# Moving the low half of every weight split from VectorE to GpSimd, in a two-layer hybrid decoder kernel

## The chip, the cores and the metric

The kernel runs on one core of a Trainium2 chip. The metric is the device time of one launch, in microseconds (us). PE is TensorE, DVE is VectorE, ACT is ScalarE, POOL is GpSimd and SP is SyncE, which here only issues transfers. These engines run their own instruction streams in order, and wait for each other on semaphores.

## The reference

Two layers of a decoder trunk over 512 tokens of width 1024, in float32. Of a layer:

```python
h = modulate(rmsnorm(x, norm_mix[l]), sh1, sc1)
proj = h @ w_in[l]
(hq, hf, hi, hg, mcq, mckv, mkr, dq, dk, dv, sq, sk, sv, gates) = jnp.split(proj, SPLIT_POINTS, axis=-1)
y_a = hgrn2_mixer(hq, hf, hi, hg, ...)      # gated linear recurrence
y_b = mla_mixer(mcq, mckv, mkr, ...)        # latent attention
y_c = diff_mixer(dq, dk, dv, ...)           # differential attention
y_d = swa_mixer(sq, sk, sv, ...)            # sliding window
branch = jnp.einsum('bsnw,nwd->bsnd', ys, w_branch[l])
merged = jnp.sum(sigmoid(gates) * branch, axis=2)
x = x + gt1 * (merged @ w_out[l])
h2 = modulate(rmsnorm(x, norm_ffn[l]), sh2, sc2)
x = x + gt2 * moe(h2, ...)                  # 16 experts, top 2
```

## The kernel before

**Split products.** The products with `w_in` and `w_out` are made of rounded numbers (fp32r). A weight w is written as high + low: high is w rounded, low is w - high rounded. The activation is split in the same way, and each product is three matmuls: high by high, high by low, low by high (`three`, L718). A weight comes from HBM into one of four slots of `ring` (128 x 2048 float32, 1 MB). ACT writes its high half into one of two buffers of `WH` (`split_high`, L1291, recorded at L1302). DVE subtracts and writes the low half over the slot itself (`split_low`, L1701, recorded at L1710, output `ring_rounded`). PE then waits for `split_ready` (`weights`, L710), and after its last matmul with them it frees the slot and the `WH` buffer. So the split of one weight can run while PE multiplies with the one before it.

There are 39 such weights in a layer: `hf`, `hq`, `hi`, `hg` (two each), `cq`, `ckv`, `gate` 0 to 15, `c` 0 to 5, `d` 0 to 2 and `out` 0 to 3. Nine of them are split in quarters (128 x 512) in the attention sweeps, six in quarters in the hgrn stage, the rest in one piece.

**Order.** Each engine has its program written out by hand. A layer runs through these stages:
- `ada`: the modulation, products with `ada_w` done on DVE (L1688, L1691), then PE adds over partitions (`section`).
- The first norm: DVE writes H for eight feature chunks (L1805), ACT rounds each, DVE writes its low half (L1815).
- `hf`, `hq`, `hi`, `hg`, `cq`, `ckv` on PE; meanwhile DVE and ACT compute decays (L1997 to L2027) in turns, and only then does DVE copy the banks of `hi` 0 out (L1830).
- hgrn: for 4 pairs of heads and 8 levels, DVE makes a decay exponent (L2056), ACT takes abs and exp, POOL multiplies it by q (L2494) and DVE by k (L2087), PE multiplies the two, DVE keeps the masked part (L2073). PE fills in with gate products.
- `SCHEDULE` (L161): norms, `c` and `d` products, the up-projections with gains and rotary on POOL (L2431, L2445 to L2449), and three sweeps over (tile, head) units, MLA, DIFF and SWA. In a unit DVE takes the row maximum (L1844 or L1840, L1847; SWA also L1851), ACT the exponent, PE transposes and multiplies. DIFF also has `combine` on DVE (L1863 to L1870), which reads both probability tiles.
- The merge of the branches, the `out` product, whose activation is split chunk by chunk (ACT L1310, DVE L1673, `acts_low`), and the experts.

`AFTER`, `IN_SWEEP`, `AFTER_SWEEP` and `strewn` say behind which step or unit of ACT's and DVE's programs a split stands.

Of the kernel before, what the change touches and what calls it, by code (L numbers as in the profile page):

```python
# [25 lines left out]
SLOT = 2048  # L26
# [184 lines left out]


def quarters(per, starts):

    at = {}
    for n, key in starts.items():
        for q in range(4):
            at.setdefault(n + q // per, []).append((key, q))
    return at
# [34 lines left out]
def build(nc, a, out, rate):  # L254

    with ExitStack() as ctx:
# [1032 lines left out]
        def _(eng):  # L1289
# [125 lines left out]
            def sweep(s):  # L1415
                for n in range(s.units + 1):
                    if n < s.units:
                        exps(s, n)
                    if n >= 1:
                        gates(s.kind, n - 1, s.units)  # L1420
                        b, k = 2 + (n - 1) % 2, len(s.blocks(n - 1))
                        eng.wait_ge(filled[b], p.next(filled[b]))
                        act(probsT[(n - 1) % 2][:, 0:k], bank3(b, k, P), ACT.Copy).then_inc(
                            emptied[b], p.gives(emptied[b]))
                    for key, q in IN_SWEEP[s.kind].get(n, ()):
                        split_high(key, q)
                if s.kind in AFTER_SWEEP:
                    split_high(AFTER_SWEEP[s.kind])

# [236 lines left out]
        def _(eng):  # L1666
# [34 lines left out]
            def split_low(key, parts=None):  # L1701


                j = ring_place(l, key)[0]
                i, m = split_place(l, key)
                size, at = split_size(key), 0
                if parts is not None:
                    size, at = SLOT // 4, SLOT // 4 * parts
                eng.wait_ge(high_ready[i], 4 * m + (4 if parts is None else parts + 1))
                ins = v.tensor_tensor(low[j][:, at:at + size], ring[:, j, at:at + size],  # L1710
                                      high[i][:, at:at + size].bitcast(F32), ALU.subtract)
                if parts is None or parts == 3:
                    ins.then_inc(split_ready[i], p.gives(split_ready[i]))

# [178 lines left out]
            def sweep(s):  # L1893
                for n in range(s.units + 2):
                    if n < s.units:
                        rowmax(s, n)
                    for key, q in IN_SWEEP[s.kind].get(n - 1, ()):
                        split_low(key, q)
# [4 lines left out]
                if s.kind in AFTER_SWEEP:  # L1903
                    split_low(AFTER_SWEEP[s.kind])

            def do(step_, i):
# [32 lines left out]
                if (step_, i) in AFTER:  # L1939
                    split_low(AFTER[step_, i])  # L1940

            for l in range(DEPTH):
# [37 lines left out]
                split_low(("hf", 0))  # L1980
# [5 lines left out]
                split_low(("hf", 1))  # L1986
# [12 lines left out]
                split_low(("hq", 1))  # L1999
# [15 lines left out]
                split_low(("hi", 0))  # L2015
# [8 lines left out]
                split_low(("hi", 1))  # L2024
# [13 lines left out]
                even_tiles(lambda t: CM[:, t, 0:256])  # L2038
                split_low(("gate", 0))
                even_tiles(lambda t: CM[:, t, 256:256 + KVR + ROPE], KVR + ROPE)  # L2040
# [35 lines left out]
                low_at = strewn(1)  # L2076
                decay(0)
                for pr in range(4):
                    for j in range(9):
# [36 lines left out]
                        if j:  # L2116
                            for key, q in low_at.get(pr * (LEVELS + 1) + j - 1, ()):
                                split_low(key, q)
                    p.mark(filled[6 + pr % 2])
                for key, q in low_at[NT * (LEVELS + 1)]:  # L2120
                    split_low(key, q)
# [5 lines left out]
                for g in range(2):  # L2127
                    for br in range(NB):
# [30 lines left out]
                        if q == 6:  # L2159
                            split_low(("out", 0))  # L2160
                acts_low(Mc[4:], M_r[4:], act_hi[4:])
                split_low(("out", 1))
                eng.wait_ge(x_back, p.next(x_back, 16))
                for c in range(NC):
# [5 lines left out]
                    if c in (1, 3):  # L2170
                        split_low(("out", 2 + c // 2))
# [183 lines left out]
        def _(eng):  # L2355
            p = Program(eng, "pool", rate)
            for sem in (*added, *qs_ready):
                eng.sem_inc(sem, 1)
# [92 lines left out]
            def do(step_, i):  # L2451
# [20 lines left out]
                elif step_ == "dif_post":  # L2472
                    for t in range(NT):
                        p.mark(handed[t % 2])
                        gains([(heads(y_tok["diff"][:, t], DH), repeat(row("diff_onorm"), DH))])
            eng.wait_ge(tables_ready, p.next(tables_ready, 4))
            p.mark(handed[1])
            for l in range(DEPTH):
# [3 lines left out]

                for pr in range(4):
                    for j in range(9):
# [11 lines left out]
                        else:  # L2496
# [3 lines left out]
                                qin_ready, p.gives(qin_ready))  # L2500
                for st, i in SCHEDULE:
                    do(st, i)

                for g in range(2):
                    for br in range(1, NB):
                        for j in range(4):
# [5 lines left out]
                                added[j % 2], p.gives(added[j % 2]))  # L2512
                p.mark(handed[0], NC // 2)
# [80 lines left out]
```

## Time and profile before

| | |
|---|---|
| median of 3 runs | 2705.16 us (2704.82 to 2709.41) |
| the profiled execution's own time | 2705.16 us |
| its span in the profile | 2703.4 us |
| PE busy | 2298.7 us, 85% |
| DVE busy | 1224.7 us, 45% |
| ACT busy | 844.0 us, 31% |
| POOL busy | 456.9 us, 17% |

A busy share is an average over all stages. What a stage is limited by is read from what its engines waited for in it. Layer 0 fills the first half of the span, and layer 1 repeats it some 1335 us later.

### The profile page before, as it was taken

What the parts mean: (1) busy time and instruction counts of PE and PEld (TensorE: products, weight loads), DVE (VectorE), ACT (ScalarE), POOL (GpSimd) and SP (SyncE); (2) the same over time, 40 slices, a digit from 0 to 9 for tenths busy, and PEclk for the clock granted to TensorE, in tenths of its full rate; (3) what the DMA queues carried; (4) which work ended last, traced back from release to release, by engine and by line L of the source; (5) the groups of instructions that cost most, each with busy time, mean ns of one, the idle gap of its engine ahead of it and who ended that gap; (6) DMA issues with size and microseconds to landing.
All of it is one profiled execution on the core that took longest, in us unless ns stands there. A gap on an engine that the chain in (4) does not pass through costs nothing.

```text
span 2703.4 us, 31949 instructions
## 1 busy us (share of the span) xinstructions
PE 2298.7 (85%) x11806; PEld 1751.3 (65%) x11806; DVE 1224.7 (45%) x2331; ACT 844.0 (31%) x1691; POOL 456.9 (17%) x457
## 2 busy tenths in 40 slices
PE   3998888969898897999759988889698979889996
PEld 2896776866673365776538867778566635567774
DVE  5738855445534432111175486554465344311113
ACT  2424424434440231111124343344344402211111
POOL 1003324020002200113100133320200012011230
PEclk8999888979998897999969998899799989889997
DMA  8222223122226454871162212322231356368502
GB/s 258 80 73 60 78 89 99 48 78 71 71 78 222 160 203 157 302 269 33 65 226 89 79 59 79 109 67 59 67 90 55 109 199 226 151 208 295 176 7 94
DMA packets 202872, 333.66 MB, mean 123 GB/s; under 512 B 31968, under 2 KB 162912, under 8 KB 186464
## 3 DMA queue, kind: packets, MB, share of 16 engines
q1 hardware_dynamic: 179792, 305.33, 33.6%
q0 software_dynamic: 19296, 19.98, 2.3%
q10 hardware_dynamic: 3632, 6.31, 0.6%
q8 instruction: 97, 1.59, 0.2%
q14 instruction: 55, 0.45, 0.1%
HBM read 352.48 MB, written 51.38 MB: 149 GB/s over the span
## 4 chain that ended last, share of the span: by engine, by line
PE 74%; DVE 9%; issue 7%; ACT 3%; DMA 3%; SPq 2%; POOL 1%; ACTq 0%; DVEq 0%; POOLq 0%
PE ps L691 69%; PE ps L689 6%; SPq L550 1%; DVE ring_rounded L1710 1%; DVE spare L1688 1%; DVE ssq L1822 1%; DMA ring<-in_w_branch 1%; POOL Y L2494 1%; DMA M<-h_rows,find_i 1%; DMA ring<-in_ada_w 1%; DVE nmax L1847 1%; ACT WH_rounded L1302 0%; DVE DQK L2073 0%; DMA bias_row<-in_router_bias 0%; DVE ps L1844 0%
## 5 line engine op out<-in xcount | busy, mean ns | idle before, releaser
L691 PE MATMUL ps<-H_rounded,WH_rounded 128*128 128x512 f32 x768 | 309.9, 404 | 0.0
L691 PE MATMUL ps<-WH_rounded,X_rounded 128*128 128x256 f32 (+1 forms) x960 | 282.0, 294 | 29.5 <-issue 29.3
L691 PE MATMUL ps<-X_rounded,WH_rounded 128*128 128x512 f32 x640 | 288.9, 451 | 14.0 <-DVE H_rounded L1815 5.9
L1710 DVE TENSOR_TENSOR ring_rounded<-ring,WH_rounded 128x512 fp32r<-128x512 f32 (+2 forms) x168 | 208.3, 1249 | 182.2 <-ACT WH_rounded L1302 181.6
L691 PE MATMUL ps<-ring_rounded,X_rounded 128*128 128x256 f32 (+1 forms) x960 | 279.1, 291 | 0.0
L691 PE MATMUL ps<-WH_rounded,H_rounded 128*128 128x256 f32 (+1 forms) x960 | 278.6, 290 | 0.0
L691 PE MATMUL ps<-Y,ring 128*128 128x512 f32 x512 | 229.4, 609 | 51.4 <-DMA ring<-in_w_branch 49.5
L691 PE MATMUL ps<-X_rounded,ring_rounded 128*128 128x512 f32 x640 | 254.3, 397 | 0.0
L1302 ACT ACTIVATE WH_rounded<-ring 128x512 fp32r<-128x512 f32 (+2 forms) x168 | 163.5, 983 | 223.7 <-PE ps L691 71.7
L691 PEld LDWEIGHTS ps<-Y,ring 128*128 128x128 f32 x512 | 99.3, 196 | 177.1 <-issue 124.3
L691 PEld LDWEIGHTS ps<-WH_rounded,X_rounded 128*128 128x128 f32 x960 | 193.1, 201 | 31.5 <-issue 31.4
L691 PEld LDWEIGHTS ps<-ring_rounded,X_rounded 128*128 128x128 f32 x960 | 193.0, 201 | 0.6 <-issue 0.5
L691 PEld LDWEIGHTS ps<-WH_rounded,H_rounded 128*128 128x128 f32 x960 | 192.5, 200 | 0.0
L2326 DVE TENSOR_TENSOR SC<-SC,ps 128x256 f32<-128x256 f32 x46 | 19.4, 422 | 357.1 <-ACT SC L1637 357.1
L691 PEld LDWEIGHTS ps<-X_rounded,WH_rounded 128*128 128x128 f32 x640 | 122.4, 191 | 82.2 <-issue 42.5
L2494 POOL TENSOR_TENSOR Y<-M,Y 128x512 f32<-128x512 f32 x56 | 81.1, 1456 | 525.7 <-ACT Y L1556 517.2
L691 PEld LDWEIGHTS ps<-H_rounded,WH_rounded 128*128 128x128 f32 x768 | 147.0, 191 | 32.3 <-issue 6.7
L691 PE MATMUL ps<-Y,M 128*128 128x256 f32 x576 | 133.0, 388 | 14.1 <-ACT M L1629 11.8
L691 PEld LDWEIGHTS ps<-X_rounded,ring_rounded 128*128 128x128 f32 x640 | 122.5, 191 | 28.5
L1688 DVE SCALAR_TENSOR_TENSOR spare<-ring,cact,spare 128x256 f32<-128x256 f32 x280 | 138.7, 562 | 0.0
L691 PE MATMUL ps<-ring,M 128*128 128x256 f32 x576 | 129.1, 381 | 7.1 <-ACT M L1629 7.1
L2511 POOL TENSOR_TENSOR M<-M,SC 128x512 f32<-128x512 f32 x48 | 62.9, 1313 | 410.9 <-DVE SC L2142 410.9
(342 smaller groups left out, 3983.3 us busy)
## 6 DMA issues: line engine op xcount, KB each, us to landing
ring<-in_w_in SPq DMA_DIRECT2D x272, 256.0 KB, 3.9
ring<-in_ada_w SPq DMA_DIRECT2D x192, 256.0 KB, 5.1
ring<-in_w_branch SPq DMA_DIRECT2D x64, 256.0 KB, 5.3
Y<-in_moe_w_gate SPq DMA_DIRECT2D x16, 1024.0 KB, 6.6
ring<-in_moe_w_up SPq DMA_DIRECT2D x16, 1024.0 KB, 5.2
gate_logits<-CM SPq DMA_DIRECT2D x44, 256.0 KB, 2.4
DVt<-gate_logits SPq DMA_DIRECT2D x8, 1024.0 KB, 7.5
SQKV<-gate_logits SPq DMA_DIRECT2D x8, 1024.0 KB, 8.5
```

Source lines behind the costliest of these rows:

```text
L550: eng.dma_start(dst, src).then_inc(slot_loaded[j], p.gives(slot_loaded[j], 16))
L689: ins = nc.tensor.transpose(o, lhsT, rhs)
L691: ins = nc.tensor.matmul(o, lhsT, rhs, start=start, stop=stop)
L1302: act(high[i][:, at:at + size], ring[:, j, at:at + size], ACT.Copy).then_inc(high_ready[i], p.gives(high_ready[i], 4 if parts is None else 1))
L1688: ins = v.scalar_tensor_tensor(out=part[i], in0=w[i][:, k], scalar=cact[:, k:k + 1], in1=part[i], op0=ALU.mult, op1=ALU.add)
L1710: ins = v.tensor_tensor(low[j][:, at:at + size], ring[:, j, at:at + size], high[i][:, at:at + size].bitcast(F32), ALU.subtract)
L1822: v.tensor_reduce(ssq[:, 0:n], tmp, AX, ALU.add).then_inc(sums_ready, p.gives(sums_ready))
L1847: red = v.tensor_reduce(nmax[:, n % 2, i:i + 1], bank(b, w), AX, ALU.max, negate=True)
L2326: v.tensor_tensor(hidden[i], gated[i], ps[:, 4 + i, FF:2 * FF], ALU.mult).then_inc(hidden_ready[i], p.gives(hidden_ready[i]))
L2494: eng.tensor_tensor(hgQs[i], hgQ[:, pr], hgE[i], ALU.mult).then_inc(qs_ready[i], p.gives(qs_ready[i]))
L2511: eng.tensor_tensor(m, m, SC[:, j], ALU.add).then_inc(added[j % 2], p.gives(added[j % 2]))
```

## The change

All of `split_low` goes from DVE's program to POOL's. The instruction is the same, a subtraction with two inputs in SBUF. In POOL's program the pieces stand behind the gains and rotary steps of the same place; `c` 5 and `gate` 5 stand after the second and the fourth up-projection instead of after `turn` 0 and 2. In the sweeps the nine weights are no longer cut in quarters: ACT's high half and POOL's low half are one instruction each, after one unit. The quarters of the hgrn stage stay, on POOL directly behind its multiplication by q. ACT's program stays otherwise as it was, and PE's and SP's are not touched.

```diff
-IN_SWEEP = {"mla": quarters(1, {2: ("gate", 6), 18: ("d", 0)}),
-            "diff": quarters(2, {4: ("gate", 9), 7: ("gate", 10), 10: ("gate", 11), 13: ("gate", 12)}),
-            "swa": quarters(1, {1: ("gate", 13), 9: ("gate", 14), 17: ("gate", 15)})}
+AFTER_UNIT = {"mla": {6: ("gate", 6), 18: ("d", 0)},
+              "diff": {4: ("gate", 9), 7: ("gate", 10), 10: ("gate", 11), 13: ("gate", 12)},
+              "swa": {1: ("gate", 13), 9: ("gate", 14), 17: ("gate", 15)}}
+LOW_AFTER = dict(AFTER)
+LOW_AFTER["up", 1], LOW_AFTER["up", 3] = LOW_AFTER.pop(("turn", 0)), LOW_AFTER.pop(("turn", 2))
...
                 # ACT, in a sweep
-                    for key, q in IN_SWEEP[s.kind].get(n, ()):
-                        split_high(key, q)
+                    if n in AFTER_UNIT[s.kind]:
+                        split_high(AFTER_UNIT[s.kind][n])
...
-            def split_low(key, parts=None):              # on DVE
-                ins = v.tensor_tensor(low[j][:, at:at + size], ring[:, j, at:at + size],
-                                      high[i][:, at:at + size].bitcast(F32), ALU.subtract)
...
-                    for key, q in IN_SWEEP[s.kind].get(n - 1, ()):
-                        split_low(key, q)
...
-                if (step_, i) in AFTER:
-                    split_low(AFTER[step_, i])
...
-                split_low(("hf", 0))
-                split_low(("hf", 1))
-                    if c == 1:
-                        split_low(("hq", 0))
-                split_low(("hq", 1))
-                split_low(("hi", 0))
-                split_low(("hi", 1))
-                    split_low(("hg", u))
-                split_low(("cq", 0))
-                split_low(("ckv", 0))
-                split_low(("gate", 0))
...
+            def split_low(key, parts=None):              # on POOL
+                eng.wait_ge(high_ready[i], 4 * m + (4 if parts is None else parts + 1))
+                ins = eng.tensor_tensor(low[j][:, at:at + size], ring[:, j, at:at + size],
+                                        high[i][:, at:at + size].bitcast(F32), ALU.subtract)
...
+                elif step_ == "sweep":
+                    for n in sorted(AFTER_UNIT[i.kind]):
+                        split_low(AFTER_UNIT[i.kind][n])
+                    if i.kind in AFTER_SWEEP:
+                        split_low(AFTER_SWEEP[i.kind])
+                if (step_, i) in LOW_AFTER:
+                    split_low(LOW_AFTER[step_, i])
...
+                for u in range(2):
+                    split_low(("hf", u))
+                for key in SPLITS[2:SPLITS.index(("gate", 1))]:
+                    split_low(key)
+                low_at = strewn(1)
...
                             eng.tensor_tensor(hgQin[pr % 2], hgQ[:, pr], hgE[i], ALU.mult).then_inc(
                                 qin_ready, p.gives(qin_ready))
+                        for key, q in low_at.get(pr * (LEVELS + 1) + j - 1, ()):
+                            split_low(key, q)
...
                     for br in range(1, NB):
+                        if (g, br) == (1, 3):
+                            split_low(("out", 0))
...
+                for u in range(1, 4):
+                    split_low(("out", u))
```

## Rows read from the trace of the kernel before

**Rows 1.** The page: busy time of each engine, share of the span, instructions.
```profile
PE 2298.7 (85%) x11806; PEld 1751.3 (65%) x11806; DVE 1224.7 (45%) x2331; ACT 844.0 (31%) x1691; POOL 456.9 (17%) x457
```

**Rows 2.** The page: the chain that ended last, by line.
```profile
PE ps L691 69%; PE ps L689 6%; SPq L550 1%; DVE ring_rounded L1710 1%; DVE spare L1688 1%; DVE ssq L1822 1%; DMA ring<-in_w_branch 1%; POOL Y L2494 1%; DMA M<-h_rows,find_i 1%; DMA ring<-in_ada_w 1%; DVE nmax L1847 1%; ACT WH_rounded L1302 0%; DVE DQK L2073 0%; DMA bias_row<-in_router_bias 0%; DVE ps L1844 0%
```

**Rows 3.** Groups by line: count, busy us, mean ns, idle before.
```profile
L1710 DVE TENSOR_TENSOR ring_rounded<-ring,WH_rounded 128x512 fp32r<-128x512 f32 (+2 forms) x168 | 208.3, 1249 | 182.2 <-ACT WH_rounded L1302 181.6
L2511 POOL TENSOR_TENSOR M<-M,SC 128x512 f32<-128x512 f32 x48 | 62.9, 1313 | 410.9 <-DVE SC L2142 410.9
L2494 POOL TENSOR_TENSOR Y<-M,Y 128x512 f32<-128x512 f32 x56 | 81.1, 1456 | 525.7 <-ACT Y L1556 517.2 <-PE ps L691 8.5
L2431 POOL TENSOR_TENSOR CM<-CM,rows 128x1024 f32<-128x1024 f32 x2 | 4.8, 2404 | 45.0 <-DVE CM L1824 45.0
```

**Rows 4.** Timeline, DVE and POOL side by side, 190 to 881 us: start, duration.
```profile
190.56 1.38 POOL L2494 TENSOR_TENSOR Y<-M,Y 128x512 f32<-128x512 f32 x1 [174.92 <-ACT Y L1556]
190.73 1.76 DVE L2087 TENSOR_TENSOR Y<-Y 128x512 f32<-128x512 f32 x1
195.19 0.69 DVE L2087 TENSOR_TENSOR Y<-Y 128x512 f32<-128x512 f32 x1
...
396.06 2.29 DVE L1710 TENSOR_TENSOR ring_rounded<-ring,WH_rounded 128x2048 fp32r<-128x2048 f32 x1
396.09 3.97 POOL L2431 TENSOR_TENSOR SQKV<-SQKV,rows 128x768 f32<-128x768 f32 x1 [24.92 <-DVE SQKV L1824]
...
822.12 1.68 DVE L1691 TENSOR_SCALAR spare<-ring,cact 128x256 f32<-128x256 f32 x2
822.39 1.26 POOL L2511 TENSOR_TENSOR M<-M,SC 128x512 f32<-128x512 f32 x1 [109.72 <-DVE SC L2142]
...
880.40 0.61 DVE L1691 TENSOR_SCALAR spare<-ring,cact 128x256 f32<-128x256 f32 x2
```

**Rows 5.** Timeline of the first norm, 61 to 69 us.
```profile
61.91 2.29 DVE L1710 TENSOR_TENSOR ring_rounded<-ring,WH_rounded 128x2048 fp32r<-128x2048 f32 x1 [1.03 <-ACT WH_rounded L1302]
62.96 1.91 ACT L1302 ACTIVATE WH_rounded<-ring 128x2048 fp32r<-128x2048 f32 x1 [1.08 <-DMA ring<-in_w_in]
...
68.35 1.42 DVE L1805 SCALAR_TENSOR_TENSOR H<-X,gain,SC 128x512 f32<-128x512 f32 x2
```

**Rows 6.** Timeline of the decays, 109 to 130 us.
```profile
109.59 1.90 ACT L1302 ACTIVATE WH_rounded<-ring 128x2048 fp32r<-128x2048 f32 x1
111.68 1.67 DVE L2013 TENSOR_SCALAR Y<-M,lbc 128x512 f32<-128x512 f32 x4
...
119.33 2.74 DVE L2020 SCALAR_TENSOR_TENSOR M<-M,lbc,Y 128x512 f32<-128x512 f32 x4 [0.56 <-ACT Y L1525]
...
124.32 5.15 DVE L2027 TENSOR_TENSOR_SCAN M<-ones,M 128x128 f32<-128x128 f32 x16
...
129.50 0.76 DVE L1830 COPY TM<-ps 128x256 f32<-128x256 f32 x2
```

**Rows 7.** The chain in order of time, 125 to 190 us: start, duration.
```profile
130.03 56.98 PE ps L691 x480
```

**Rows 8.** Busy time by window, the hgrn stage: PE, PEld, DVE, ACT, POOL, clock.
```profile
190.00:325.00 135.00, 115.58 (x863) 89.99 (x864) 113.97 (x173) 58.94 (x106) 46.38 (x32) 0.96 0.22 67
```

**Rows 9.** Timeline of a DIFF unit, 631 to 641 us.
```profile
631.79 1.14 ACT L1302 ACTIVATE WH_rounded<-ring 128x512 fp32r<-128x512 f32 x2
...
635.40 0.35 DVE L1868 TENSOR_SCALAR SC<-SC,dr 128x256 f32<-128x256 f32 x1
...
636.33 0.44 PE L689 MATMUL ps<-ident,SC 128*128 128x128 f32 x2 [0.27 <-DVE SC L1870]
...
640.33 0.50 PE L691 MATMUL ps<-X_rounded,WH_rounded 128*128 128x512 f32 x1 [1.12 <-DVE ring_rounded L1710]
```

**Rows 10.** Timeline at the start of the `out` product, 947 to 952 us.
```profile
947.69 1.79 POOL L2511 TENSOR_TENSOR M<-M,SC 128x512 f32<-128x512 f32 x1 [2.17 <-DVE SC L2142]
948.24 2.99 DVE L1673 TENSOR_TENSOR M_rounded<-M,H_rounded 128x512 fp32r<-128x512 f32 x3
```

More of the change, by code:

```diff
@@ L210 @@
          ("d", 0): ("d", 2), ("d", 1): ("gate", 7), ("d", 2): ("gate", 8)}
[L213 to L219, printed above, removed]
-IN_SWEEP = {"mla": quarters(1, {2: ("gate", 6), 18: ("d", 0)}),
-            "diff": quarters(2, {4: ("gate", 9), 7: ("gate", 10), 10: ("gate", 11), 13: ("gate", 12)}),
-            "swa": quarters(1, {1: ("gate", 13), 9: ("gate", 14), 17: ("gate", 15)})}
+AFTER_UNIT = {"mla": {6: ("gate", 6), 18: ("d", 0)},
+              "diff": {4: ("gate", 9), 7: ("gate", 10), 10: ("gate", 11), 13: ("gate", 12)},
+              "swa": {1: ("gate", 13), 9: ("gate", 14), 17: ("gate", 15)}}
 AFTER_SWEEP = {"mla": ("d", 1)}
+LOW_AFTER = dict(AFTER)
+LOW_AFTER["up", 1], LOW_AFTER["up", 3] = LOW_AFTER.pop(("turn", 0)), LOW_AFTER.pop(("turn", 2))
 MERGE_BANKS = (0, 1, 5)
@@ L1902, in sweep @@
                         tile_out(s, s.tile(n - 2))
-                if s.kind in AFTER_SWEEP:
-                    split_low(AFTER_SWEEP[s.kind])
             def do(step_, i):
@@ L2034, in _ @@
                     even_tiles(lambda t: TM[:, t, u * 256:(u + 1) * 256])
-                    split_low(("hg", u))
-                split_low(("cq", 0))
-                split_low(("ckv", 0))
-                even_tiles(lambda t: CM[:, t, 0:256])
-                split_low(("gate", 0))
-                even_tiles(lambda t: CM[:, t, 256:256 + KVR + ROPE], KVR + ROPE)
+                for at, n in ((0, 256), (256, KVR + ROPE)):
+                    even_tiles(lambda t: CM[:, t, at:at + n], n)
                 eng.wait_ge(k_ready, p.next(k_ready))
@@ L2074, in keep @@
                             emptied[b], p.gives(emptied[b]))
-                low_at = strewn(1)
                 decay(0)
@@ L2115, in _ @@
                                     eng.wait_ge(vector_step, p.given(vector_step))
-                        if j:
-                            for key, q in low_at.get(pr * (LEVELS + 1) + j - 1, ()):
-                                split_low(key, q)
                     p.mark(filled[6 + pr % 2])
-                for key, q in low_at[NT * (LEVELS + 1)]:
-                    split_low(key, q)
                 for st, i in SCHEDULE:
@@ L2158, in _ @@
                             acts_low(Mc[0:4], M_r[0:4], act_hi[0:4])
-                        if q == 6:
-                            split_low(("out", 0))
                 acts_low(Mc[4:], M_r[4:], act_hi[4:])
-                split_low(("out", 1))
                 eng.wait_ge(x_back, p.next(x_back, 16))
@@ L2169, in _ @@
                         handed[i], p.gives(handed[i]))
-                    if c in (1, 3):
-                        split_low(("out", 2 + c // 2))
                 eng.wait_ge(handed[2], p.next(handed[2]))
@@ L2356, in _ @@
             p = Program(eng, "pool", rate)
+            def split_low(key, parts=None):
+                j = ring_place(l, key)[0]
+                i, m = split_place(l, key)
+                size, at = split_size(key), 0
+                if parts is not None:
+                    size, at = SLOT // 4, SLOT // 4 * parts
+                eng.wait_ge(high_ready[i], 4 * m + (4 if parts is None else parts + 1))
+                ins = eng.tensor_tensor(low[j][:, at:at + size], ring[:, j, at:at + size],
+                                        high[i][:, at:at + size].bitcast(F32), ALU.subtract)
+                if parts is None or parts == 3:
+                    ins.then_inc(split_ready[i], p.gives(split_ready[i]))
             for sem in (*added, *qs_ready):
@@ L2500, in _ @@
                                 qin_ready, p.gives(qin_ready))
+                        for key, q in low_at.get(pr * (LEVELS + 1) + j - 1, ()):
+                            split_low(key, q)
+                for key, q in low_at[NT * (LEVELS + 1)]:
+                    split_low(key, q)
                 for st, i in SCHEDULE:
```

8 lines of the change are left out of this document (removed).

## The prediction

> **What bounds the kernel now.** I read the page first: PE is busy 85% of the span, DVE 45%, POOL 17% [rows 1]. By these shares the change looks free: 208.3 us of work leave an engine with 45% for one with 17% [rows 1, 3]. The chain of work that ended last says how little of it can be won: PE has three quarters of it, the low half of the split on DVE only 1% [rows 2]. One per cent of the 2703.4 us span, at most 1.5% with rounding, is 27 to 40 us. That is the ceiling of the gain from taking it off DVE. Then I read the groups by line for the price on POOL, and the timeline stage by stage for what stands beside each split, above all for what DVE and POOL do to each other.
>
> **The price of a piece.** On DVE a whole split takes 2.29 us [rows 4 to 6]. POOL's trace has no subtraction of 2048 elements and none that writes fp32r. Its nearest rows are additions and products of 512 elements, mean 1.31 and 1.46 us, and one of 1024, 2.40 us [rows 3]. So 512 further elements cost 2.40 - 1.31 = 1.09 us, and 2048 cost 1.31 + 3 x 1.09 = 4.6 us; four times the dearer row is 5.8 us. The rows differ by length as the first sum has it, I take 4.6 us. A quarter costs 1.3 us on POOL. The Trainium skill (GPSIMD Engine Reference, section 3.1) has 4497 ns for such an addition of 2048 on GpSimd against 2293 ns on VectorE; with it each of the splits on the path below would be 0.1 us shorter, some 2 us in the sum.
>
> **What a piece on POOL does to DVE.** This decides the case. A POOL product runs from 190.56 for 1.38 us, and a DVE product that starts at 190.73 takes 1.76 us; the same line takes 0.69 us with POOL idle [rows 4]. DVE lost 1.07 us, nearly the whole of POOL's rest. The other way round, DVE's split from 396.06 holds back a POOL gain that takes 3.97 us [rows 4], and a gain of 768 elements alone costs by the slope above about 1.9 us. So two instructions that both read two operands from SBUF run one after the other, and the second waits out the first. DVE's TENSOR_SCALAR has one SBUF operand and is held up too: two of L1691 take 1.68 us beside POOL's addition of 1.26 us, and 0.61 us alone [rows 4]. About 0.2 us of a POOL instruction is free for DVE. A whole split on POOL therefore holds such a DVE instruction up for as much as 4.4 us, where the split on DVE itself took 2.29 us. The Trainium skill has this as a rule (SBUF — State Buffer, section "Who interferes with whom"): a VectorE instruction with two SBUF inputs, or in a two-port mode, and a GpSimd instruction that reads SBUF exclude each other for the whole instruction. The trace agrees, within that 0.2 us. By the rule in full each hold-up below would be 0.2 us longer, some 3 us in all.
>
> I go through a layer and ask in each place what is just behind the split on DVE. What follows holds for both layers.
>
> *First norm.* Now: the split of `hf` 0 at 61.91, H at 68.35 [rows 5]. After: POOL does `hf` 0 from 61.9 to 66.5, and `hf` 1, whose high half is ready at 62.96 + 1.91 = 64.9, to 71.1. H reads X and SC, both in SBUF, so it starts at 71.1: +2.8 us. PE waits for these chunks. The 2.29 us that the split takes from DVE here are won in front of the same block and lost in it.
>
> *Decays.* ACT ends the high half of `hi` 0 at 109.59 + 1.90 = 111.5, DVE's L2013 would start at 111.68 [rows 6]. POOL takes its turn first and holds until 116.0: +4.3 us for DVE and for ACT, which goes on from there. Then `hi` 1: L2020, 2.74 us, now ends at 119.33 + 2.74 + 4.3 = 126.4; POOL's split is due at about 125.4 and ends between 130.0 and 131.0. The scan, 5.15 us, ends at 135.2 to 136.2, now 129.47 [rows 6]. PE starts at 130.03 what follows the copy of 129.50, and is then busy without a break for 56.98 us [rows 6, 7]. There is no slack: +5.7 to +6.7, I take +6.2 us, the 4.3 in it.
>
> *hgrn.* DVE is busy 114.0 of 135 us, PE 115.6 [rows 8]. So at most 19.4 us can be won here. Off DVE go 24 quarters of 0.6 to 0.7 us, some 15 us, and the collisions that they suffer. On POOL come 24 x 1.3 us. In a unit the decay exponent and the product by k take 0.6 us each of time that excludes POOL, and POOL's product and quarter 1.1 each: 3.4 us of a unit's 135 / 36 = 3.75 us. The quarter starts right behind POOL's product, when DVE is about to ask for the next exponent. I take +2 us; -8 if DVE slips in between, +10 if they queue.
>
> *Norms, `c`, `d`, up.* Gain: DVE's split no longer stands in front of POOL's gains, as it did at 396.09, 2 us [rows 4]. Loss: where a split stood on DVE ahead of a reduction and a product by rsq, the reduction runs early, but the product waits for POOL's end, 4.6 instead of 2.29 us after the high half, and the reduction, ACT's step and dispatch hide all but some 0.6 us of it; three places. Late in the up-projections `ada` on DVE meets rotary and `gate` 5 on POOL. I take +2 us (-2 to +6). `hq`, `hg`, `cq`, `ckv`, `gate` 0 I cost at nothing: a weight keeps PE busy for 56.98 / 5 = 11.4 us [rows 7], its successor's halves take 1.9 + 4.6 us, and DVE only copies from PSUM there. Without that cover each would cost 2.3 us.
>
> *DIFF.* ACT's whole high half starts at 631.79 and ends at 633.7, POOL's low half at 638.3. `combine` (L1868 and L1870, now from 635.40, of the two held-up kinds) waits for it and ends, with its 0.9 us, at about 639.1; PE needs it at 636.33 and has no cover, it waits already 0.27 us [rows 9]. +2.8 us. Against it stands PE's wait of 1.12 us for the low half at 640.33 [rows 9], which goes, since 638.3 is early enough. Four weights, +1.7 each: +7 us (+2 if `combine` slips past, +12 at 5.8 us a piece).
>
> *MLA, SWA.* The maxima read PSUM; only SWA's one-column L1851 reads two SBUF operands, and its result is due one unit later. +0.5 us (0 to +4).
>
> *`out`.* POOL's last addition ends at 949.5, `out` 1 follows to 954.1. Of DVE's low halves of the merged chunks, in a row from 948.24 to 951.23 [rows 10], two come after it: 955.3. PE needs them within its first `out` products. +4 us (0 to +5).
>
> **Sum.** 2.8 + 6.2 + 2 + 2 + 7 + 0.5 + 4 = 24.5 us a layer, 49 us in two. The profiled execution has a span of 2703.4 us and took 2705.16 us itself, which is also the median of the three runs. 2705.2 + 49 = 2754 us.
>
> **Rivals.**
> - *Queues everywhere.* The same collisions, with 5.8 us a piece or with the hgrn stage limited by the exclusion (+8 more), the end of up (+4) and the one-column step of SWA (+3): some 15 us more a layer, 2785 us. For it: hgrn's 3.4 of 3.75 us. Against it: the quarters are short, and DVE has 21 us of idle time there.
> - *Faster.* DVE is freed and the exclusion falls into its idle time. One mechanism: DVE's instruction asks just before POOL's, so POOL waits and DVE runs on, as POOL did at 396.09. In the decays the order is decided by 0.2 us (111.5 against 111.68). If POOL always lost, 27 to 40 us are won: 2671 us. It decides when the collisions cost less than 14 to 20 us a layer. Against it: in the first norm and in DIFF the order isn't close.
> - *Nothing to see.* PE's queued work covers half of the hold-ups and the gains cancel the rest: 2705 us. For it, PE has 85% and could be behind in DIFF; against it, the two places where it has no slack [rows 7, 9].
> - *A milder loss.* Only the decays and the first norm cost, (2.8 + 6.2) x 2 = 18 us: 2723 us.
>
> **How the numbers follow.** The forecast has a chance of 0.55, queues everywhere 0.17, the milder loss 0.15, nothing to see 0.05, faster 0.08. A measurement of this kernel tells 0.2% (5.4 us) from no change: faster 0.08, same 0.05, slower 0.87. The range goes from the milder loss down to 2715, and up to the dear pieces, 2805. The likeliest case's own range is 2735 to 2778.
>
> **What would show it.** L2013 starting some 4 us after ACT's high half of `hi` 0, with about 6 us of PE's idle time before `hi` 1; L1805 starting after POOL's second split; L1868 and L1870 stretched to 3 us or more in four DIFF units, and PE waiting for them; DVE busy not down by 208 us but by less, since instructions that wait are recorded longer; POOL's whole split at 4.5 to 4.7 us. Wrong would be: a piece on POOL far from 4.6 us, DVE's instructions keeping their lengths beside it, or PE's gaps closing in the hgrn stage.

## The result and the profile after

The changed kernel takes 2770.66 us (median of 4 runs, 2767.07 to 2778.42); the kernel before, run on the same chips, 2706.76 us (2704.82 to 2709.41). The ratio is 1.024, with a 95% interval of 1.021 to 1.027: slower by 64 us, against a forecast of 49. The profiled execution took 2774.28 us, span 2772.5, 69.1 us over that of before.

The page: busy time of each engine, the chain by line, and the group of the low half on POOL. They answer to [rows 1 to 3].

```profile
PE 2325.6 (84%) x11806; PEld 1768.9 (64%) x11806; DVE 1189.6 (43%) x2163; ACT 837.6 (30%) x1637; POOL 816.6 (29%) x571
PE ps L682 63%; PE ps L680 5%; DVE spare L1679 2%; SPq L541 1%; DVE dr L1842 1%; DVE ssq L1799 1%; DMA ring<-in_ada_w 1%; DMA ring<-in_w_branch 1%; ACT WH_rounded L1293 1%; POOL Y L2470 1%; POOL ring_rounded L2315 1%; DVE SC L1679 1%; DMA M<-h_rows,find_i 1%; DVE nmax L1824 1%; DVE M_rounded L1664 1%
L2315 POOL TENSOR_TENSOR ring_rounded<-ring,WH_rounded 128x2048 fp32r<-128x2048 f32 (+2 forms) x114 | 368.6, 3235 | 766.0 <-ACT WH_rounded L1293 766.0
```

DVE gave up 208.3 us of splits [rows 3] and is busy only 35.1 us less. The other 173 us, net, are its instructions waiting, recorded as longer ones. The chain has gained a line, L1842, which is a product of one column per partition; before, it was too small to be listed. POOL's busy time by shape, whole pieces and quarters:

```profile
L2315 POOL TENSOR_TENSOR ring_rounded<-ring,WH_rounded 128x2048 fp32r<-128x2048 f32 x64 | 295.1, 4613 | 742.8 <-ACT WH_rounded L1293 742.8
L2315 POOL TENSOR_TENSOR ring_rounded<-ring,WH_rounded 128x512 fp32r<-128x512 f32 x48 | 67.6, 1410 | 10.6 <-ACT WH_rounded L1293 10.6
```

A whole piece is 4.61 us: the price was right. Where the time went I read by comparing the start of the same ACT instructions in both traces. What each stage added, layer 0 and layer 1: first norm +2.7 and +6.2; decays +5.6 and +6.1; hgrn -0.8 and 0; norms to up +1 and +1.6; DIFF +12 and +11; SWA +4.6 and +4; the merge +2 and +2; `out` +7.1 and +7.1. The rest is within 2 us; the expert stage, which has no split, moved by -2 to +4 us between traces.

*Decays*, ACT, DVE and POOL (start, duration), answering to [rows 6]:

```profile
113.56 5.96 DVE L1979 TENSOR_SCALAR Y<-M,lbc 128x512 f32<-128x512 f32 x4
...
125.50 7.02 DVE L1985 SCALAR_TENSOR_TENSOR M<-M,lbc,Y 128x512 f32<-128x512 f32 x4 [2.76 <-ACT Y L1516]
132.55 5.16 DVE L1991 TENSOR_TENSOR_SCAN M<-ones,M 128x128 f32<-128x128 f32 x16
...
113.45 4.60 POOL L2315 TENSOR_TENSOR ring_rounded<-ring,WH_rounded 128x2048 fp32r<-128x2048 f32 x1 [7.70 <-ACT WH_rounded L1293]
127.34 4.63 POOL L2315 TENSOR_TENSOR ring_rounded<-ring,WH_rounded 128x2048 fp32r<-128x2048 f32 x1 [9.29 <-ACT WH_rounded L1293]
```

POOL starts 0.11 us ahead of DVE's four TENSOR_SCALARs, which take 5.96 us instead of 1.67: +4.3, as forecast. The next four are caught by the second piece, and take 7.02 instead of 2.74 us. The forecast had the scan behind them wait for that piece; it keeps its 5.16 us, and the delay of the chain is much the same. PE waited 3.16 us here (until 129.22) and then ran at a granted clock of 0.50 for 6 us, but that cost nothing more: the block behind it starts 0.52 us after the copy behind the scan (137.75, 138.27), as before (129.50, 130.03).

*First norm, layer 1.* DVE and POOL:

```profile
1429.29 4.21 DVE L1944 TENSOR_TENSOR neglam<-lams 128x1 f32<-128x1 f32 x1
1433.53 4.42 DVE L1947 TENSOR_TENSOR neglam<-neglam,lic 128x1 f32<-128x1 f32 x1
...
1427.83 10.10 POOL L2315 TENSOR_TENSOR ring_rounded<-ring,WH_rounded 128x2048 fp32r<-128x2048 f32 x2 [57.09 <-ACT WH_rounded L1293]
```

Two one-column instructions, 0.15 and 0.16 us before, wait out a whole piece each; the forecast had looked at layer 0 only.

*DIFF.* DVE and PE in the unit of [rows 9], then busy time by window (PE, PEld, DVE, ACT, POOL, then the granted clock as a share of full speed, the DMA engines' busy share and GB/s), the wait and the 6 us behind it:

```profile
642.72 4.34 DVE L1842 TENSOR_TENSOR dr<-dr,neglam 128x1 f32<-128x1 f32 x1
647.10 0.35 DVE L1845 TENSOR_SCALAR SC<-SC,dr 128x256 f32<-128x256 f32 x1
647.49 0.48 DVE L1847 SCALAR_TENSOR_TENSOR SC<-SC,dr 128x256 f32<-128x256 f32 x1
648.03 0.69 PE L680 MATMUL ps<-ident,SC 128*128 128x128 f32 x2 [3.21 <-DVE SC L1847]
```
```profile
640.00:648.00 8.00, 4.83 (x23) 3.34 (x21) 6.61 (x8) 3.59 (x7) 4.55 (x1) 0.95 0.69 197
648.00:654.00 6.00, 5.97 (x17) 4.32 (x18) 3.11 (x9) 1.41 (x5) 0.00 (x0) 0.50 0.00 0
654.00:656.00 2.00, 2.00 (x13) 1.68 (x12) 0.00 (x0) 0.07 (x1) 0.00 (x0) 0.99 0.03 8
```

PE's wait for `combine` grew from 0.27 to 3.21 us: +2.9, and 2.8 was forecast. The instruction that waited is not one of the two named in the forecast: those keep their 0.35 and 0.48 us, and the one-column product ahead of them takes 4.34 us instead of 0.16 (3.28 to 4.36 in the eight units). What was not forecast is the second window: PE went idle at 2.4 GHz and came back at 1.2 GHz (clock 0.50), and stayed there for 6 us. PE waited so in four units of each layer, 2.91 to 3.21 us each, and in each layer the clock fell behind three of them, in layer 0 for 6, some 3.4 and some 3 us.

*SWA.* One unit of DVE, ACT and PE:

```profile
780.17 4.46 DVE L1828 TENSOR_TENSOR nmax<-nmax,nsink 128x1 f32<-128x1 f32 x1
784.66 0.29 ACT L1399 ACTIVATE esink<-rows,nmax 128x1 f32<-128x1 f32 x1 [4.67 <-DVE nmax L1828]
785.46 0.44 PE L680 MATMUL ps<-ident,SC 128*128 128x128 f32 x2 [2.21 <-ACT SC L1402]
```

Again a product of one column. ACT's exponents wait for it, PE for them, 2.21 us, and 1.6 us after the wait the clock falls too:

```profile
787.10:790.50 3.40, 3.40 (x12) 2.72 (x12) 0.97 (x3) 1.55 (x5) 0.00 (x0) 0.51 0.05 20
```

*`out`.* DVE, POOL and PE, answering to [rows 10], and two windows:

```profile
974.95 7.92 DVE L1664 TENSOR_TENSOR M_rounded<-M,H_rounded 128x512 fp32r<-128x512 f32 x4
976.74 4.97 POOL L2315 TENSOR_TENSOR ring_rounded<-ring,WH_rounded 128x2048 fp32r<-128x2048 f32 x1
982.32 0.79 PE L682 MATMUL ps<-H_rounded,WH_rounded 128*128 128x512 f32 x1 [3.97 <-DVE M_rounded L1664]
```
```profile
982.30:988.50 6.20, 6.18 (x15) 4.83 (x16) 1.31 (x2) 0.00 (x0) 0.00 (x0) 0.50 1.02 423
988.50:994.00 5.50, 5.50 (x26) 4.56 (x25) 0.75 (x1) 1.14 (x1) 0.00 (x0) 1.00 1.01 427
```

DVE's third low half (977.26, 5.00 us) waits for the piece on POOL, PE for it, 3.97 us, and then 15 products take the 6.2 us in which at full clock there would be 29. The wait is the +4 of the forecast, the clock adds 3.

### The profile page after: what moved, and what is told of

Same layout as the page of the kernel before. It is cut to its first block, busy times and chain, and to the rows that moved or that the text cites. A ratio compares the mean times of both kernels' runs of the same rounds, so it can differ in the third digit from the quotient of the medians.

```text
span 2772.5 us, 31839 instructions
## 1 busy us (share of the span) xinstructions
PE 2325.6 (84%) x11806; PEld 1768.9 (64%) x11806; DVE 1189.6 (43%) x2163; ACT 837.6 (30%) x1637; POOL 816.6 (29%) x571
## 4 chain that ended last, share of the span: by engine, by line
PE 68%; DVE 13%; issue 7%; ACT 5%; DMA 4%; SPq 2%; POOL 2%; ACTq 0%; POOLq 0%; DVEq 0%
PE ps L682 63%; PE ps L680 5%; DVE spare L1679 2%; SPq L541 1%; DVE dr L1842 1%; DVE ssq L1799 1%; DMA ring<-in_ada_w 1%; DMA ring<-in_w_branch 1%; ACT WH_rounded L1293 1%; POOL Y L2470 1%; POOL ring_rounded L2315 1%; DVE SC L1679 1%; DMA M<-h_rows,find_i 1%; DVE nmax L1824 1%; DVE M_rounded L1664 1%
## 5 line engine op out<-in xcount | busy, mean ns | idle before, releaser
L2315 POOL TENSOR_TENSOR ring_rounded<-ring,WH_rounded 128x2048 fp32r<-128x2048 f32 (+2 forms) x114 | 368.6, 3235 | 766.0 <-ACT WH_rounded L1293 766.0
L1293 ACT ACTIVATE WH_rounded<-ring 128x2048 fp32r<-128x2048 f32 (+2 forms) x114 | 154.5, 1355 | 241.7 <-PE ps L682 85.1
L1679 DVE SCALAR_TENSOR_TENSOR spare<-ring,cact,spare 128x256 f32<-128x256 f32 x280 | 154.8, 619 | 0.0
L1402 ACT ACTIVATE SC<-ps,nmax 128x256 f32<-128x256 f32 (+3 forms) x192 | 94.3, 493 | 129.5 <-DVE nmax L1824 129.4
```

The lines of the kernel that those rows point to most:

```text
L1293: act(high[i][:, at:at + size], ring[:, j, at:at + size], ACT.Copy).then_inc(high_ready[i], p.gives(high_ready[i], 4 if parts is None else 1))
L1402: act(probs[n % 2][i][:, 0:w], bank(b, w), ACT.Exp, bias=nmax[:, n % 2, i:i + 1], accum_out=total).then_inc((handed if s.kind == "diff" el ...
L1679: ins = v.scalar_tensor_tensor(out=part[i], in0=w[i][:, k], scalar=cact[:, k:k + 1], in1=part[i], op0=ALU.mult, op1=ALU.add)
L2315: ins = eng.tensor_tensor(low[j][:, at:at + size], ring[:, j, at:at + size], high[i][:, at:at + size].bitcast(F32), ALU.subtract)
```

## The experiments

Theory: each instruction of DVE that takes SBUF in a certain way waits out POOL's piece, and behind a wait of some 3 us PE also runs slower. Rivals: POOL delivers the weight late; ACT's whole high halves delay the exponents; the delays are time lost elsewhere. All variants that move low halves use one helper, which says for each weight who does its low half; both engines have their `split_low`, each in the place that it has in the kernel before (DVE) or after (POOL).

**The sweeps' splits as before**, the rest as changed:

```diff
+def on_pool(key):
+    return not (key in [k for d in AFTER_UNIT.values() for k in d.values()])
...
-                    if n in AFTER_UNIT[s.kind]:
-                        split_high(AFTER_UNIT[s.kind][n])
+                    for key, q in IN_SWEEP[s.kind].get(n, ()):
+                        split_high(key, q)
```

> The changed kernel, but the nine weights that are split inside the three sweeps (MLA 2, DIFF 4, SWA 3) go as in the kernel before: quarters on ACT and on DVE, one unit behind. All other low halves stay whole on POOL. In the trace of the changed kernel the DIFF sweep lost 12 us in the first layer and 10 in the second, the SWA sweep 4.6 and 4. Theory (one SBUF-reading instruction of DVE waits out the POOL piece, PE runs dry for 3 us and its clock then falls): these 30 us come back, 2740 us (2734 to 2746), PE's waits for L1847's SC in DIFF under 0.5 us, the stages ahead of the sweeps unchanged. Rival (the sweeps' loss comes from time already lost before them, transfers out of step): no more than 10 us come back, 2760 or more.

Measured: 2743.87 us (2737.34 to 2748.48), 26.8 less than the changed kernel; ratio to before 1.013 (1.011 to 1.015). DIFF added 0 and 0. The theory holds, 3 us short of the 30: in this trace SWA still added 5.6 us in layer 0 and 1.6 in layer 1, with its splits where they were before. That is the clock. Early in this sweep PE waits 6.4 us in every trace, before included, and then runs for a while at 0.50: 4.6 us before (713.4 to 718.0), 5.3 us in the changed kernel (734.0 to 739.3), and in this run

```profile
720.30:737.40 17.10, 17.07 (x46) 12.73 (x47) 5.45 (x17) 7.04 (x25) 0.00 (x0) 0.50 0.04 16
```

12.5 us more than before at half the clock cost some 6 us. Why this stretch differs between traces is not shown. In the changed kernel it is nearly as before, so SWA's +4 there is the change's: the wait of 2.21 us, which stands only in traces with POOL's whole pieces in SWA, and half of the 3.4 us behind it.

**High halves whole on ACT, low halves whole on DVE in the sweeps:**

```diff
+def on_pool(key):
+    return not (key in [k for d in AFTER_UNIT.values() for k in d.values()])
+IN_SWEEP = {k: {n: [(key, None)] for n, key in d.items()} for k, d in AFTER_UNIT.items()}
```

> The changed kernel, but in the sweeps the low halves go whole to DVE, one unit behind the whole high half on ACT. So ACT works as in the changed kernel, and POOL has no piece there. Theory (exclusion): nothing is held up by POOL; DVE's whole piece of 2.3 us stands in front of combine in four DIFF units, which costs PE a wait of about 0.8 us instead of 3.2, too short for its clock to fall: 2744 us (2738 to 2752). Rival one (ACT's whole high half of 1.9 us delays the exponents, and POOL has nothing to do with it): no change, 2765 to 2775. Rival two (any unit in which DVE is late by 2 us or more lets the clock fall): 2755 to 2762.

Measured: 2752.96 us (2749.39 to 2756.22), 17.7 less than changed, 9 more than expected. PE's waits for `combine` are 1.26 to 2.17 us instead of 0.8, and DIFF added 2.0 and 0.4 us. A wait of 2.17 us stands in both layers; behind it the clock fell to 0.50 for 3.4 us in layer 0 and stayed in layer 1, so the rival with the falling clock is half right. MLA added 3.6 us in layer 0 (and about 3 in layer 1), where I expected nothing. The trace shows why: DVE's whole piece stands ahead of a row maximum, ACT's exponent waits for that, PE for the exponent, and in layer 0 PE then ran at 0.50 from 485.9 to 489.3.

```profile
481.69 2.29 DVE L1721 TENSOR_TENSOR ring_rounded<-ring,WH_rounded 128x2048 fp32r<-128x2048 f32 x1 [1.24 <-ACT WH_rounded L1311]
484.68 0.47 ACT L1420 ACTIVATE SC<-ps,nmax 128x256 f32<-128x256 f32 x1 [2.51 <-DVE nmax L1858]
485.30 0.44 PE L698 MATMUL ps<-ident,SC 128*128 128x128 f32 x2 [1.46 <-ACT SC L1420]
```

ACT's whole pieces are not the cause of the loss in DIFF, nor of this one: the changed kernel has the same pieces on ACT, and MLA added only 0.8 us in each layer there.

**The sweeps in quarters on ACT and on POOL:**

```diff
+def on_pool(key):
+    return True
...
+                    for n in sorted(IN_SWEEP[i.kind]):
+                        for key, q in IN_SWEEP[i.kind][n]:
+                            split_low(key, q)
```

> The changed kernel, but the high halves of the nine weights in the sweeps go in quarters on ACT, spread over units as in the kernel before, and POOL does each low quarter as its high quarter is ready. The same work on POOL, in pieces of 1.3 us instead of 4.6. Theory (exclusion, a held-up instruction waits only for the piece that is under way): each of 16 quarters in DIFF holds up combine by at most 1.1 us, of which PE's slack of some 0.3 us takes a part, and PE's gaps stay under 1 us, so that its clock does not fall; DIFF loses 3 to 8 us a layer instead of 10 to 12, SWA about 0 instead of 4: 2755 us (2747 to 2762). Rival (POOL is late with the weight as a whole, whatever the size of the pieces): 2768 to 2775. Rival (DVE is not held up by short pieces at all): 2740, as if the sweeps' low halves were on DVE.

Measured: 2730.66 us (2723.1 to 2737.3), 40 less than changed and less than either side expected, even the one by which DVE isn't held up. It is: DVE and POOL of the same unit, in this run:

```profile
642.69 1.05 DVE L1878 TENSOR_TENSOR dr<-dr,neglam 128x1 f32<-128x1 f32 x1
643.78 0.35 DVE L1881 TENSOR_SCALAR SC<-SC,dr 128x256 f32<-128x256 f32 x1
641.18 2.54 POOL L2381 TENSOR_TENSOR ring_rounded<-ring,WH_rounded 128x512 fp32r<-128x512 f32 x2 [30.50 <-ACT WH_rounded L1313]
```

The one-column product waits 0.9 us, for the quarter that is under way. But two quarters on DVE, 1.4 us, no longer stand ahead of `combine` either, so PE's wait for it in this unit (0.27 us before) is gone, and DIFF added -5.0 and -5.0 us: faster than in the kernel before. The length of the piece decides, not the engine.

**`hf`, `hq` and `hi` back on DVE:**

```diff
+def on_pool(key):
+    return key[0] not in ("hf", "hq", "hi")
```

> The changed kernel, but the low halves of hf, hq and hi (six weights, first norm and decays) are DVE's again, where the kernel before has them; everything else as changed. In the trace of the changed kernel the first norm lost 2.7 us in layer 0 and 6.2 in layer 1, the decays 5.8 and 6.1. Theory (these are hold-ups of DVE by POOL where PE has no slack): 21 us come back, 2750 us (2744 to 2756), and L2013 starts at once after ACT's high half of hi 0. Rival (the later stages absorb part of the delay anyhow, since hgrn was found shorter by 0.8 us than before): 10 to 14 us, 2757 to 2761.

Measured: 2750.93 us (2749.95 to 2753.11), 19.7 less than changed: what the traces gave for these stages, and the rival's 10 to 14 is out. L2024, the former L2013, takes 1.68 us again.

**PE kept at work through the waits:** the changed kernel, and

```diff
+            def fill(b, count):
+                for _ in range(count):
+                    mm(bank(b), act_hi[0][:, tt(0)], act_hi[0], last=True)
...
+                    if ready is not None and k == NC - 2:
+                        free(7)
+                        fill(7, 17)
...
+                b = 2 + n % 2
+                if s.kind == "diff" and n in AFTER_UNIT["diff"]:
+                    free(b)
+                    fill(b, 12)
```

> The changed kernel, and in the places where PE ran dry behind a held-up DVE instruction it is kept at work: 12 products of 128x512 whose result is written over, ahead of PE's wait for the probabilities in DIFF units 4, 7, 10 and 13, and 17 of them ahead of the seventh chunk of the first out product. The hold-ups of DVE by POOL stay as they are. In the trace of the changed kernel PE's wait of 3.2 us in DIFF and of 3.97 us in out were each followed by some 6 us at the lower of the two clock levels (granted clock 0.50), in which a product of 512 columns takes 0.43 us of PE's time instead of 0.23. Theory (the loss beyond what was forecast, 3 to 5 us a layer in DIFF and 3 in out, is the clock that falls after such a wait): the granted clock stays at 1.00 there, out loses 4 us a layer and not 7, DIFF 6 to 8 and not 10 to 12: 2757 us (2751 to 2762). Rival one (the excess is more waiting, on POOL or on transfers; the clock is only seen beside it): nothing comes back, 2770 us. Rival two (the filling products are themselves late or in the way): 2775 or more.

Measured: 2760.34 us (2759.86 to 2764.78), 10.3 less than changed, though nothing was taken out and 130 products were put in. The windows behind the first DIFF wait and behind the wait in `out`, in this run:

```profile
647.00:655.00 8.00, 7.48 (x39) 5.67 (x40) 4.68 (x14) 1.79 (x6) 0.00 (x0) 1.00 0.00 0
...
976.00:982.00 6.00, 6.00 (x27) 4.92 (x28) 1.19 (x2) 0.00 (x0) 0.00 (x0) 1.00 1.01 425
```

The clock stays at 1.00 there, and DIFF added 6.2 and 6.1 us instead of 12 and 11, `out` 4.4 and 4.3 instead of 7.1. That is what the prediction had for the hold-ups alone (7 and 4). Both rivals fall.

**Only DIFF's quarters on POOL, the rest as before:**

```diff
+def on_pool(key):
+    return key in AFTER_UNIT["diff"].values()
```

> The kernel before, with one thing changed: the low quarters of the four weights that are split in the DIFF sweep go to POOL; all else stays on DVE. With quarters on POOL the DIFF stage was 5 us shorter than before in both layers (in the run with all low halves on POOL and the sweeps in quarters). Theory (two quarters of DVE, 1.4 us, no longer stand in front of combine, and POOL's piece of 1.27 us holds combine's first instruction up by 1.1 us only; PE's small waits there go): 2695 us (2691 to 2700), faster than the kernel before. Rival (those 5 us were only a part of the earlier delay caught up again, by transfers that were further ahead): 2705 us.

Measured: 2697.76 us (12 runs, 2685.05 to 2704.03); ratio to before 0.9967 (0.9953 to 0.9982). In this batch the kernel before spread over 2695.13 to 2713.99, so the difference is small beside the spread, but the interval excludes 1, and DIFF added -5.1 and -5.0 us in the trace. The profiled execution is the fastest of the twelve (2685.05 us, 20 below that of before); the other 10 us lie in stages that the edit doesn't touch.

**All three sweeps' quarters on POOL, the rest as before:**

```diff
+def on_pool(key):
+    return key in [k for d in AFTER_UNIT.values() for k in d.values()]
```

> As the run with the DIFF quarters on POOL alone, and the quarters of MLA and SWA there too. Beside quarters on POOL, MLA moved by +0.5 and SWA by +2 us a layer, but SWA moved by +2 to +6 as well where its splits stood as in the kernel before, so that this is near the spread of one trace. Theory: POOL's short pieces cost nothing in sweeps whose reductions read PSUM: 2695 us (2691 to 2700), the same as with DIFF alone. Rival (the one-column product in SWA, held up by 1.1 us in 12 units, delays the exponents): 2700 to 2705.

Measured: 2697.08 us (2687.12 to 2700.89), ratio 0.9956 (0.9940 to 0.9971), no different from DIFF alone. DIFF added -5.0 and -5.0 again. This version, the one before it and the mixture below beat the kernel before by 0.3 to 0.4%.

**`out` back on DVE:**

```diff
+def on_pool(key):
+    return key[0] != "out"
```

> The changed kernel, but the four out weights' low halves are DVE's again, where the kernel before has them. In the trace of the changed kernel the out stage lost 7 us a layer (4 of them before PE's first out product goes on, 3 after it, at the lower clock), and the first norm of the second layer 6.2 us: two one-column instructions of DVE there took 4.21 and 4.42 us beside POOL's pieces for hf, and this stays. Theory: 14 us come back, 2757 us (2751 to 2761). Rival (the additions of the merge on POOL and the splits on DVE wait for one another just as long): 2765 or more.

Measured: 2762.46 us (2761.26 to 2767.89), 8.2 less than changed by the medians, and 13 by the profiled executions (2761.26 against 2774.28). In the trace `out` added 0.0 and 0.0 us. The theory's mechanism holds; by the medians its 14 us is too much, and the gap of 5 us between the two counts is as large as the spread of single runs.

**The exclusion by itself:**

```diff
+            for k, kind in enumerate(kinds):
+                eng.wait_ge(dve, n)
+                kind().then_inc(dve, 1)
+                eng.wait_ge(pool, 2 * k + 3)
+                v.memset(done[:, 0:1], 0.0).then_inc(dve, 1)
+                eng.wait_ge(dve, n + 2)
+                kind().then_inc(dve, 1)
...
```

> Not the kernel: its work is left out, the output is zeros. Ten instructions of DVE, each alone and then begun just behind an instruction of POOL on 128x2048; for eight of them POOL's is the subtraction with two SBUF operands, for the last two a memset and a copy, beside a DVE product of 512 with two SBUF operands; and an ACT copy of 128x2048 alone and beside POOL's subtraction. Theory (two engines with SBUF operands exclude each other, as read in the kernel's trace): DVE's product of one column, product of 512, TENSOR_SCALAR and copy from SBUF take 4.0 to 4.6 us beside the subtraction (0.16, 0.7, 0.3 and 0.3 to 0.7 alone); the reduction, the copy from PSUM, the addition onto PSUM with one SBUF operand and the memset keep their times; ACT's copy keeps its 1.9 us. Beside POOL's memset DVE's product is not held up. Rival (the stretch is shared bandwidth, which both lose in proportion): the one-column product stays under 0.5 us, and the wide ones take about twice their time.

DVE, each kind alone and then (second of its line) beside POOL; the last two rows are POOL's instructions beside the last two of DVE:

```profile
3.10 0.16 DVE L271 TENSOR_TENSOR O<-A,C 128x1 f32<-128x1 f32 x1
4.59 4.39 DVE L271 TENSOR_TENSOR O<-A,C 128x1 f32<-128x1 f32 x1
15.12 0.43 DVE L273 TENSOR_SCALAR O<-A 128x512 f32<-128x512 f32 x1
15.92 4.57 DVE L273 TENSOR_SCALAR O<-A 128x512 f32<-128x512 f32 x1
21.40 4.58 DVE L274 COPY O<-A 128x512 f32<-128x512 f32 x1
27.15 0.69 DVE L275 TENSOR_REDUCE O<-A 128x4 f32<-128x512 f32 x1
32.55 0.69 DVE L276 COPY O<-ps 128x512 f32<-128x512 f32 x1
37.95 0.70 DVE L277 TENSOR_TENSOR ps<-ps,A 128x512 f32<-128x512 f32 x1
48.69 0.69 DVE L279 TENSOR_TENSOR O<-A,C 128x512 f32<-128x512 f32 x1
51.37 2.23 DVE L280 TENSOR_TENSOR O<-A,C 128x512 f32<-128x512 f32 x1
...
48.46 1.80 POOL L315 MEMSET Z<- 128x2048 f32 x1
51.16 1.89 POOL L317 COPY Z<-X 128x2048 f32<-128x2048 f32 x1
```

The one-column product takes 0.16 us alone and 4.39 beside POOL, 4.23 more; the product of 512, 4.84 instead of 0.69, 4.15 more (a little over the 4.0 to 4.6 us expected). The wait is a fixed one, whatever the width, which refutes shared bandwidth. Held up: two SBUF operands, and TENSOR_SCALAR and COPY from SBUF, which alone run 512 elements in 0.43 us. Not held up: the reduction (0.69), the copy from PSUM (0.69), the addition with one operand in PSUM (0.70), DVE's memset; nor ACT's copy, 1.91 us both times. Beside POOL's memset DVE is free, beside its copy it is not (2.23 us). The Trainium skill states this (SBUF — State Buffer, section "Who interferes with whom"): a reduction never contends here, a memset on GpSimd doesn't block DVE's second operand, the two-port forms do, and PE and ACT wait for nobody. This run's rows agree; PE isn't in it.

**Every whole piece on POOL cut in four:** as the run with the sweeps in quarters on POOL, and

```diff
+                cuts = 4 if parts is None else 1
+                for x in range(at, at + size, size // cuts):
+                    y = x + size // cuts
+                    ins = eng.tensor_tensor(low[j][:, x:y], ring[:, j, x:y], high[i][:, x:y].bitcast(F32), ALU.subtract)
```

> All low halves on POOL as in the run with the sweeps in quarters (2730.7 us), and now the whole pieces of the other stages cut in four on POOL as well: four subtractions of 512 elements in a row, 5.1 us instead of 4.55 in all, with the high halves whole on ACT as before. Theory (a DVE instruction waits only for the POOL instruction that is under way, so four short ones let it in between): L2013's hold-up falls from 4.3 us to about 1.1, the two one-column instructions of the second layer's first norm from 4.2 and 4.4 to 1.2 each or less, and POOL's pieces are later in return; decays lose 2 to 3 us a layer instead of 6, the first norm 1 to 3: 2718 us (2711 to 2726). Rival (the weight is late on POOL, whatever the pieces): 2730 to 2736, since POOL's sum is longer by 0.6 us a piece.

Measured: 2714.34 us (9 runs, 2706.86 to 2718.59), ratio to before 1.0018 (1.0004 to 1.0031). The same subtractions on the same engine, in pieces of a quarter: 56 of the 64 us are gone, 16 of them beyond what the quarters in the sweeps gave; `out` added 2.0 and 2.0 us instead of 7, layer 1's first norm 1.4 instead of 6.2. The two one-column instructions of layer 1's first norm:

```profile
1407.87 0.96 DVE L1986 TENSOR_TENSOR neglam<-lams 128x1 f32<-128x1 f32 x1
1408.87 1.20 DVE L1989 TENSOR_TENSOR neglam<-neglam,lic 128x1 f32<-128x1 f32 x1
```

Of the decays I expected 1.1 us at the former L2013; it takes 5.76 us in this run, since its four instructions each meet a quarter. The stage added 4.6 and 6.3 us, not 2 to 3, where the changed kernel added 5.6 and 6.1 and the run with only the sweeps in quarters 6.6 and 7.6: cutting helps one instruction, hardly a row of them.

**A mixture for gain:** before, with DIFF's and hgrn's quarters and the whole pieces of `hg`, `cq`, `ckv` and `gate` 0 on POOL.

```diff
+def on_pool(key):
+    return key in [*AFTER_UNIT["diff"].values(), ("hg", 0), ("hg", 1), ("cq", 0), ("ckv", 0), ("gate", 0),
+                   ("gate", 1), ("gate", 2), ("gate", 3), ("gate", 4), ("c", 0), ("c", 1)]
```

> The kernel before, but on POOL: the DIFF quarters, the quarters of the hgrn stage (24 a layer), and the whole pieces of hg, cq, ckv and gate 0, where DVE only copies from PSUM. Theory: DIFF gives 5 us a layer as in the run with it alone, the hgrn stage between +1 and -1 as in all runs so far, the four whole pieces nothing: 2695 us (2690 to 2702), no better than DIFF alone. Rival (DVE, freed of its 24 quarters, shortens the hgrn stage by 3 us or more once nothing ahead of it is late): 2688 or less. Rival (the exclusion costs in the hgrn stage what it was forecast to, 2 us or more): 2702 or more.

Measured: 2699.34 us (2689.68 to 2705.11), ratio 0.9962 (0.9948 to 0.9975). hgrn added -1.6 and -0.8, DIFF -5.0 and -5.0. Both rivals fall: it is DIFF that gains, and next to nothing else.

## Why the prediction was right, and where it missed

- *Sign and mechanism.* Right. Slower, because DVE's instructions wait out POOL's piece; shown in isolation (4.23 us for one column) and by the four-way cut (64 us of loss become 8 by the medians, 5 by the ratio).
- *The piece:* 4.6 us forecast, 4.61 measured.
- *First norm:* +2.8 forecast, +2.7 in layer 0. Layer 1 lost 6.2: "What follows holds for both layers" failed here. In layer 1 two one-column instructions stood behind the pieces, and their hold-ups added up: 4.06 + 4.26 - 2.29 for the split that left DVE, some 6 us.
- *Decays:* +6.2 forecast, +5.6 and +6.1, with its 4.3 at L2013 met; the second piece held up L2020 and not the scan, with nearly the same effect. Putting this and the first norm back gave 19.7 us.
- *hgrn:* +2 forecast, -0.8 and 0 measured, and between -4.1 and 0 in the other traces with POOL's quarters there. This step missed: the collisions are there (DVE busy 110.2 of 135 us after and 113.97 before [rows 8], though 23 quarters left it), but PE did not wait longer for them, for POOL 7.0 us where it was 7.6, for DVE 2.4 where it was 4.0.
- *Norms to up:* +2 forecast, +1 and +1.6.
- *DIFF:* +7 forecast, +12 and +11. This is the step that missed most. The hold-up was sized rightly (PE's wait +2.9 us in the unit shown), though not on the lines named: "L1868 and L1870 stretched to 3 us or more" did not come, the one-column product ahead of them (4.34 us) took the wait. Left out was the clock behind it. In layer 0 PE ran 6 + 3.4 + 3 = 12.4 us at 1.2 GHz, and lost half of that; with PE kept at work DIFF added 6.2 and 6.1.
- *SWA:* +0.5 forecast, +4.6 and +4. "Its result is due one unit later" was wrong: ACT's exponents wait for L1828 in the same unit. PE's wait of 2.21 us and half of the 3.4 us at the lower clock behind it make 3.9.
- *`out`:* +4 forecast, +7.1: 3.97 us of wait, as reckoned, and 3 us at the lower clock.
- *The sum:* the clock adds 14 us by the fill run's profile (2759.86 against 2774.28; 10 by the medians), layer 1's norm 3.4, SWA 7.6, the merge 4; hgrn gives 4.8 back, the norms 1.4. 49 + 14 + 3.4 + 7.6 + 4 - 4.8 - 1.4 = 72, where the profiles differ by 69. The merge's 4 us are not settled: it added up to 2.9 us in a layer of the mixture, too, where it is as before. So 29 us that the forecast left out stand against 6 that did not come, and it is in part luck that its 49 is no further from the measured 64.
- *The rivals:* By the total alone "queues everywhere" (2785) is as near as the forecast (2754). Its terms decide against it: the pieces were not dear (4.61 us, not 5.8) and hgrn lost nothing; only its SWA step came, and it didn't name the clock either. In the decays POOL asked 0.11 us ahead of DVE, so the loss went the way of the forecast; the mechanism of the faster rival (DVE first) was not seen in the places where PE has no slack.

## What to carry to other kernels

An engine's idle share doesn't say what work on it costs: ask which instructions of the neighbour read the same memory and who waits for them, down to products of one column, since the wait can be as long as the other's whole instruction. Work on POOL beside a tight DVE chain belongs in short pieces, started where DVE reads PSUM. When a forecast gives PE a wait of 3 us, add the time that it then runs at half the clock; in this case that was up to as much again, and nothing behind two of the eight waits in DIFF.

## What the runs showed of the hardware

- A DVE product of one column per partition, 0.16 us alone, took 4.39 us beside a POOL subtraction of 2048 elements: the wait is nearly the whole rest of the other instruction.
- POOL's memset of 2048 elements (1.80 us) held up nothing, its copy of the same size (1.89 us) did: the product of 512 took 2.23 instead of 0.69 us.
- PE waited 3.21 us in DIFF and 3.97 us in `out`, came back at a granted clock of 0.50 and stayed there for 6 us. Behind a wait of 2.21 us (until 785.5) it ran 3.4 us at 0.51 (from 787.1), while behind waits of 2.92 us (until 668.7) and 3.08 us (until 2082.1) it stayed at 1.00: the length of the wait alone does not tell. With products that nobody reads in the wait, the clock stayed at 1.00.
- The same stretch at 0.50 early in SWA, behind the same wait of 6.4 us, lasted 4.6 us in one trace and 17.1 us in another, which moved the stage by 5.6 us.
